# Masking the padded S5 and query inputs on VectorE as they leave the bank, with the constants sent at other places

**Trace summary.** One profiled execution on the slowest core, in us unless ns is written; L12 is line 12 of the kernel. 1 busy time (PEld: TensorE's weight loads), 2 busy tenths in 40 slices (PEclk: granted clock), 3 DMA queues, 4 the chain that ended last, 5 costly groups with the idle time before them and its releaser, 6 DMA issues.

```text
span 343.8 us, 4360 instructions; the slowest of 8 cores (332.4 to 343.8 us)
## 1 busy us (share of the span) xinstructions
PE 289.4 (84%) x1338; PEld 144.7 (42%) x1338; DVE 162.7 (47%) x364; ACT 75.7 (22%) x148; POOL 44.7 (13%) x87
## 2 busy tenths in 40 slices
PE   8898799349999486793899999999899999859683
PEld 2233233044843152451658346455553433325452
DVE  4488888991484998933384562801322000000013
ACT  1734351056505042000310001314020210200001
POOL 0640001986030000020011200000000000000000
PEclk9999999859999969699579999999999999976997
DMA  6999999991789949999975979999999999999920
GB/s 137 316 347 340 333 334 313 324 323 39 217 216 305 332 162 283 334 319 322 333 270 173 331 256 279 352 323 357 315 312 337 325 336 328 328 313 340 347 94 31
DMA packets 28319, 97.78 MB, mean 284 GB/s; under 512 B 3285, under 2 KB 4383, under 8 KB 27274
## 3 DMA queue, kind: packets, MB, share of 16 engines
q1 hardware_dynamic: 22610, 81.21, 73.1%
q0 software_dynamic: 3520, 12.85, 11.1%
q10 hardware_dynamic: 2168, 3.46, 3.2%
HBM read 96.72 MB, written 0.26 MB: 282 GB/s over the span
## 4 chain that ended last, share of the span: by engine, by line
PE 41%; DMA 30%; DVE 12%; issue 5%; SPq 4%; ACT 3%; ACTq 2%; POOL 1%; DVEq 0%; POOLq 0%
PE bank L1475 18%; DMA slot_rows<-in_w 11%; PE bank L1447 10%; DMA mod<-in_mod_first 9%; DMA slab_pair<-in_mod_late 8%; DMA negpad<-in_negpad 2%; DVE slab_pair L1076 2%; PE bank L1464 2%; SPq L552 2%; ACTq L791 2%; PE bank L1615 2%; SPq L544 1%; DVE cx L1153 1%; POOL uj L631 1%; PE bank L1539 1%
## 5 line engine op out<-in xcount | busy, mean ns | idle before, releaser
L1475 PE MATMUL bank<-slot_rows,h 128*64 128x512 f32 x224 | 52.0, 598 | 1.2 <-PE bank L1447 1.1
L1447 PE MATMUL bank<-slot_values,h 128*128 128x384 f32 x128 | 48.5, 538 | 0.0
L1076 DVE SCALAR_TENSOR_TENSOR slab_pair<-slab_pair,cfb 128x1024 f32<-128x1024 f32 x24 | 28.3, 1221 | 25.9 <-DMA slab_pair<-in_mod_late 25.9
L1464 PE MATMUL bank<-h,slot 128*128 128x512 f32 x80 | 37.4, 623 | 0.8 <-DMA slot<-in_mqk 0.8
L1447 PEld LDWEIGHTS bank<-slot_values,h 128*128 128x128 f32 x128 | 26.4, 211 | 19.1 <-issue 6.1
L1475 PE MATMUL bank<-slot_rows,a 128*64 128x256 f32 x176 | 25.5, 427 | 9.0 <-DMA slot_rows<-in_w 8.9
L1475 PEld LDWEIGHTS bank<-slot_rows,h 128*64 128x64 f32 x224 | 16.7, 136 | 31.9 <-issue 31.9
L1424 PE MATMUL bank<-h,slot 128*128 128x512 f32 x48 | 22.4, 605 | 4.5 <-ACT h L719 4.3
L1464 PEld LDWEIGHTS bank<-h,slot 128*128 128x128 f32 x80 | 15.6, 200 | 21.0 <-issue 20.9
L1475 PEld LDWEIGHTS bank<-slot_rows,a 128*64 128x64 f32 x176 | 14.0, 151 | 19.9 <-issue 17.5
L1076 DVE SCALAR_TENSOR_TENSOR mod<-mod,cfb 128x1024 f32<-128x1024 f32 x16 | 19.0, 1222 | 5.4 <-DMA mod<-in_mod_first 5.3
(11 more groups left out here) (267 smaller groups left out, 354.2 us busy)
## 6 DMA issues: line engine op xcount, KB each, us to landing
slot_rows<-in_w SPq DMA_DIRECT2D x54, 512.0 KB, 18.5
slot_rows<-in_w_in SPq DMA_DIRECT2D x24, 512.0 KB, 14.2
slab_pair<-in_mod_late POOLq DMA_DIRECT2D x12, 1024.0 KB, 12.1
mod<-in_mod_first SPq DMA_DIRECT2D x8, 1024.0 KB, 24.0
slot_gate_query<-in_w SPq DMA_DIRECT2D x16, 384.0 KB, 16.7
slab<-in_mod_late SPq DMA_DIRECT2D x8, 512.0 KB, 17.5
slot_rows<-in_up SPq DMA_DIRECT2D x8, 512.0 KB, 7.8
slot_rows<-in_out SPq DMA_DIRECT2D x8, 512.0 KB, 14.8
```

The source lines that it names most:

```text
L1076: return V.scalar_tensor_tensor(out=src, in0=src, scalar=1.0, in1=cfb[:], op0=ALU.mult, op1=ALU.mult, accum_out=modc[:, i:i + 1])
L1447: ins = mm(ps[step_bank(s)][:, 0:MW], h[:, k, i * P:(i + 1) * P], unit_view(u)[:, k % VK], start=(k == 0), stop=(k == KB - 1))
L1464: ins = mm(ps[step_bank(s)][:], unit_view(u)[:, k], h[:, k], start=(k == 0), stop=(k == KB - 1))
L1475: ins = mm(ps[bank][TOK * e:TOK * e + TOK, 0:n], tokens, unit_view(u)[:, e, c0:c0 + n], start=first, stop=last)
```

**Timings so far.**

- median time of 3 runs: 346.44 us (345.74 to 355.93)
- profiled execution: time, span of its slowest core: 345.36 us, 343.8 us
- TensorE / VectorE / ScalarE / GpSimd busy: 84% / 47% / 22% / 13%
- read from HBM: 96.72 MB, 282 GB/s over the span
- angle table on VectorE: 58.2 to 68.6 us
- a 128x512 VectorE product that reads a bank (L1024 to L1027): 0.68 us
- window step ("mqk", 2) on TensorE (L1464): from 76.5 us, 7.0 us
- S5 input products on TensorE (L1549): from 89.1 us
- first rotation on VectorE (L1024): from 91.3 us
- second rotation on VectorE (L1024): from 110.6 us

**Task.**

```python
h = _rmsnorm(x, norm1_g) * (1.0 + sc1) + sh1          # sh1, sc1: silu(c) @ mod_w
z = h @ w_in + b_in                                   # u, m_qk, m_v, ..., gates
y_s5 = _s5(s5_u, ...)                                 # scan over time of B u
cx = silu(_causal_conv(m_qk, conv_w, conv_b))         # queries and keys of the mLSTM
merged = g_s5 * y_s5 @ w_up_s5 + g_m * y_m @ w_up_mlstm + g_f * y_f @ w_up_fox
x = x + g1 * (merged @ w_out)
```

**Patch.** VectorE adds the bias and multiplies by the mask in one instruction, straight from the bank, for both u blocks and the three m_qk blocks; ScalarE's evacuations and GpSimd's products of them are gone. vmask and negpad are sent in pass 1 of the h loop, const and selp in pass 3, mofq in pass 5, instead of after it. ScalarE places B before it sends u. The five new instructions stand among the B blocks and slabs of VectorE; the S5 input products go before the lag kernels on TensorE, and GpSimd clears hkr at its start.

```diff
@@ GpSimd
+            G.memset(hkr[:], 0.0).then_inc(s_ones, 1)
...
-            G.memset(hkr[:], 0.0)
-            pool.wait_ge(s_mask, 32)
-            for i in range(2):
-                pool.wait_ge(s_ev, STEPS.index(("u", i)) + 1)
-                G.tensor_tensor(uj[:, i], uj[:, i], vmask[:].rearrange("p (c j) -> p j c", j=CH),
-                                ALU.mult).then_inc(s_um, 1)
...
-            for i in range(3):
-                pool.wait_ge(s_ev, STEPS.index(("mqk", i)) + 1)
-                G.tensor_tensor(mqk[:, i], mqk[:, i], vmask[:], ALU.mult).then_inc(s_cm, 1)
@@ ScalarE
-            act.dma_start(const[:], t_in["const"]).then_inc(s_cst, 16)
-            act.dma_start(vmask[:], t_in["vmask"]).then_inc(s_mask, 16)
-            act.dma_start(selp[:], t_in["selp"]).then_inc(s_cst, 16)
-            act.dma_start(negpad[:], t_in["negpad"]).then_inc(s_mask, 16)
-            act.dma_start(mofq[:], t_in["mofq_bias"]).then_inc(s_mfb, 16)
+                if k == 1:
+                    act.dma_start(vmask[:], t_in["vmask"]).then_inc(s_mask, 16)
+                    act.dma_start(negpad[:], t_in["negpad"]).then_inc(s_mask, 16)
+                if k == 3:
+                    act.dma_start(const[:], t_in["const"]).then_inc(s_cst, 16)
+                    act.dma_start(selp[:], t_in["selp"]).then_inc(s_cst, 16)
+                if k == 5:
+                    act.dma_start(mofq[:], t_in["mofq_bias"]).then_inc(s_mfb, 16)
...
-            evac(0)
-            evac(1)
-            evac(2)
-
+            place_b(3)
+            place_b(2)
+            place_b(1)
+            place_b(0)
             act.wait_ge(s_um, 2)
...
-            place_b(3)
-            place_b(2)
-            place_b(1)
-            place_b(0)
-            evac(3)
...
             place_lags()
-            evac(4)
             evac(5)
@@ VectorE
+            def masked_out(s):
+                kind, i = STEPS[s]
+                dve.wait_ge(w_mm, DONE[STEPS[s]])
+                if s == 0:
+                    dve.wait_ge(s_h, KB)
+                    dve.wait_ge(s_mask, 32)
+                if kind == "u":
+                    V.scalar_tensor_tensor(out=uj[:, i], in0=ps[step_bank(s)][:].rearrange("p (c j) -> p j c", j=CH),
+                                           scalar=vec[:, V_U + i:V_U + i + 1],
+                                           in1=vmask[:].rearrange("p (c j) -> p j c", j=CH), op0=ALU.add,
+                                           op1=ALU.mult).then_inc(s_um, 1)
+                else:
+                    V.scalar_tensor_tensor(out=mqk[:, i], in0=ps[step_bank(s)][:],
+                                           scalar=vec[:, V_MQK + i:V_MQK + i + 1], in1=vmask[:], op0=ALU.add,
+                                           op1=ALU.mult).then_inc(s_um, 1)
...
             b_block(3)
+            masked_out(0)
+            masked_out(1)
             b_block(2)
             b_block(1)
             b_block(0)
+            masked_out(2)
             angle_table()
-            slabs(0, NFIRST_SLABS)
+            masked_out(3)
+            slabs(0, 6)
+            masked_out(4)
+            slabs(6, NFIRST_SLABS)
@@ TensorE
                 if s == 4:
-                    s5_lags()
                     s5_in(0)
                     s5_in(1)
+                    s5_lags()
```

More of the change, by code:

```diff
@@ L88 @@
 NFULL = 9
+NMASKED = 5
 OWNS = [("mf", k) for k in range(KB)] + [("g", KB * b + k) for b in range(3) for k in range(KB)]
@@ L384, in build @@
         s_apow = sem("s5_powers")
-        s_um = sem("s5_u_masked")
+        s_um = sem("masked_step_out")
         s_u4 = [sem(f"s5_u_by_chunk_position{i}") for i in range(2)]
@@ L419, in build @@
         s_slabd = sem("slab_added")
-        s_cm = sem("conv_input_masked")
         s_conv = sem("conv_ready")
@@ L739, in evac @@
                 src = ps[step_bank(s)]
[L740 to L746, removed]
+                if kind == "f":
                     A(fparts[:], src[:], ACT.Copy).then_inc(s_ev, 1)
@@ L764, in place_lags @@
                 act.wait_ge(s_km, 1)
+                act.wait_ge(s_ones, 3)
                 for rows in range(CH):
@@ L1143, in slabs @@
                     add_slab(q)
+            def masked_out(s):
[13 more added lines that the diff above has]
+                                           op1=ALU.mult).then_inc(s_um, 1)
             def conv(i):
-                dve.wait_ge(s_cm, i + 1)
+                dve.wait_ge(s_um, 3 + i)
                 def wc(tap):
@@ L1434, in bank_free @@
                     pe.wait_ge(s_vev, b - NFULL + 1)
+                elif b >= NMASKED:
+                    pe.wait_ge(s_ev, b - NMASKED + 1)
                 else:
-                    pe.wait_ge(s_ev, b + 1)
+                    pe.wait_ge(s_um, b + 1)
             def window(s):
@@ L1468, in gather_gate_rows @@
                 pe.wait_ge(s_cst, 32)
-                pe.wait_ge(s_ev, 6)
+                pe.wait_ge(s_ev, 1)
                 mm(ps[step_bank(5)][0:GROWS, :], gathers, fparts[:], start=True, stop=True).then_inc(s_fgm, 1)
@@ L1535, in s5_lags @@
                 pe.wait_ge(s_bpad, 4)
-                pe.wait_ge(s_ev, NFIRST)
+                pe.wait_ge(s_um, NFIRST)
                 for i in range(NS5):
@@ L1646, in fox_scores @@
                     pe.wait_ge(s_qb, 1)
-                    pe.wait_ge(s_ev, NFULL)
+                    pe.wait_ge(s_ev, NFULL - NMASKED)
                     pe.wait_ge(s_mp, 2)
```

**Effect.** The kernel now needs 3.6% less time.

The changed kernel took 333.69 us (median of 4 runs, 332.06 to 335.53); on the same chip the ratio of its time to that of the kernel before is 0.964, with a 95% interval of 0.959 to 0.969. The forecast was 337 us, between 330 and 342. The profiled execution took 333.32 us, with a span of 331.8 us. Ratios rest on undisturbed runs alone: two of the four of the kernel before (345.74 and 346.44 us; the others took 352.74 and 355.93 us), one of the four with all five constants alone sent early, and in two experiments too few for a ratio, of which only medians and traces are used.

A forecast was written before the change was run, and what follows sets the result against it. The prediction held that one chain behind late masks idles TensorE and the transfers, and that transfers limit from there on. Of 11.9 us lost, 3 stay and 9 are gained: 346.4 - 9, about 337 us, between 330 and 342.

The forecast's parts named there:

- the head of the chain: Before the B transposes: masks sent after the last h block land at 58.5 us, holding u's masking, its reordering and B.
- the idle transfer engines: Three stretches of 8 us where transfers are busy only 0.39, 0.62 and 0.50: 11.9 us of lost transfer time.
- Its opening: Where the change acts, no engine is at its limit; TensorE idles 10.0 us and resumes B transposes at 73.1 us.
- The fused instruction: Both u blocks masked by about 55 us, in two VectorE instructions near 0.7 us each.
- The delay ahead of the transposes: Second query block ends about 2 us later than before; TensorE reaches the transposes at about 64 us, 9 us earlier.
- the delay of the h loop: About 0.6 MB of constants sent among the modulation weights the h loop awaits: an estimated 1 to 2 us added.
- The slab pairs: First slab pair, no longer behind the third query block's mask, sent near 75 us into the idle transfer stretch.
- The recovered transfer time: Of the 11.9 us of transfer time lost, 3 stay and 9 are gained; VectorE's S5 chain would allow 12.
- later losses: After the idle transfer stretch, later waits keep their length, so the 9 us gain stays whole.
- the forecast's sum: Whole kernel: 346.4 - 9 is about 337 us, from 11.9 us of lost transfer time with 3 staying.

**Why the prediction was right, and where it was off.**

**The main cause is the landing of two small transfers.** In the kernel before, vmask and negpad were sent after the last block of h, at 48.5 and 49.9 us, and landed at 58.5 us; GpSimd's mask of u, the reordering of u, the placing of B and TensorE's transposes all stood behind them, and TensorE idled 10.0 us. The changed kernel sends them at 30.4 and 30.7 us. Sending only these two transfers that early, in pass 1 of the h loop, with nothing else changed, gave a ratio of 0.978 (336.89 us beside 344.43 us); the whole change, timed again on the same chip, gave 0.980 (337.46 us). On another chip, the whole change with its constants sent late again kept only 0.994. So on the chip where both were timed the early masks are enough. Without them the rest gives 0.6%, though not as a fair price of the rest: in that run VectorE's fused instruction waited for the masks, and TensorE stood 7.65 us for the bank that it had not yet emptied. In the runs of the result, where the whole change gave 0.964, the masks were not sent early alone; whether the rest adds something there is not shown.

**The path was read rightly.** The prediction named the late masks as the head of the chain, and the idle transfer engines between 74 and 98 us as the place where the time is won. The time lost there fell from 11.9 to 1.8 us. Its opening, that no engine is at its limit where the change acts, was too broad: TensorE idled 10.0 us before 73.1 us, but from 74 to 98 us it was busy for all of the 24 us. What TensorE did was late: SyncE's queue waited up to 19.8 us for its third query block to free a weight slot, and 8.9 us at most after the change. More bytes in the idle stretch were no cure: with the first slab pairs alone sent 13.8 us earlier the idle time moved behind 98 us, and the ratio was 0.997.

**The fused instruction was mis-sized.** Masking u on VectorE was reckoned at about 0.7 us per block, from a 128x512 product that reads a bank in 0.68 us. It took 1.11 us per block, while the same operation on the m_qk blocks took 0.75 us; the u instruction reads bank and mask with a stride of four elements, the other one straight. That the stride is the reason was not tried by itself. A stride on the bank alone cost ScalarE nothing: in the kernel before it emptied the u banks, with the same stride, in 0.68 us each, and an m_qk bank in 0.69 us. The tiles u and m_qk of the changed kernel (minimum/median/maximum in ns):

```profile
L1132 DVE SCALAR_TENSOR_TENSOR uj<-bank,vec,vmask x2: 1097/1106/1115, 54.8 to 55.8; 128x512 f32<-128x512 f32 x2
```

```profile
L1137 DVE SCALAR_TENSOR_TENSOR mqk<-bank,vec,vmask x3: 745/746/751, 61.5 to 77.7; 128x512 f32<-128x512 f32 x3
```

**The delay ahead of the transposes was under-sized.** The forecast had the second query block end about 2 us later than before and the transposes at about 64 us, 9 us earlier. The block ended 4.9 us later, and the transposes came at 68.0 us, 5.1 us earlier. The forecast's 64 us also left out a piece of TensorE's own work: in the kernel before a gate and query piece of 2.16 us followed the block, until 63.1 us, so that 2 us later would have been 65 us. In the kernel before, ScalarE emptied the banks of u at 50.8 and 51.4 us, and the next query block waited 0.8 us for its weights. In the changed kernel VectorE empties them, behind its coefficients and the first B block, at 54.8 and 55.8 us, so TensorE stands 3.07 us; the block behind that wait then took 8.80 us for 16 matmuls instead of 7.11 us, at a granted clock of 0.79 in 58 to 66 us. With the delay of the h loop, 1.0 us, these make the 4.9 us. With the masks alone sent early and ScalarE emptying the banks, TensorE waited 1.1 us there, for weights, the block took 7.10 us and the transposes came at 64.9 us. Emptying and masking in one instruction ties the freeing of the bank to the arrival of the mask and to VectorE's queue.

**The slab pairs counted for less than was thought.** They were to be sent near 75 us; they were sent at 82.3 us, because GpSimd's small products for the powers had first to end. They did land before VectorE came to them, and the second rotation began at 94.4 us instead of 110.6. On the chip where both were timed it began at 94.6 us in the changed kernel and at 101.0 us with the masks alone sent early. But the S5 sum on TensorE stands behind other steps of its program: there it began at 114.6 us without a wait in the changed kernel, and at 111.9 us, after a wait of 1.55 us, with the masks alone. Of the 6.4 us nothing arrives. The new order of the S5 work even had a price: ScalarE places the lag kernels later, and TensorE waited 1.0 us for that in the changed kernel, 2.3 us when it was timed again. In 74 to 98 us the transfers lost 5.5 us with the masks alone and 2.9 us in the changed kernel timed beside it, and the two took the same time (the column before the last is the DMA share; masks alone first):

```profile
74.00:98.00 24.00, 24.00 (x127) 12.96 (x127) 15.96 (x36) 5.56 (x13) 10.16 (x12) 0.95 0.77 236
```

```profile
74.00:98.00 24.00, 21.68 (x114) 12.37 (x113) 22.93 (x51) 7.09 (x14) 8.85 (x14) 0.88 0.88 265
```

The pairs alone, sent early in the kernel before, gave 0.997.

**The recovered transfer time was a little under-sized.** The sum was 9 us: 3 of the 11.9 us were to stay idle, and later losses were to keep their length. 1.8 us stayed, and in 98 to 146 us the loss fell from 5.0 to 1.9 us, because the S5 sum, which opens a group of weight slots, came 10.2 us earlier. After 146 us the loss grew by 0.7 us. So the trace's gain is 12 us.

**TensorE gained more than the kernel, which bears out that the transfers limit.** Behind the transposes it was 4.1 us ahead of the kernel before (a query step at 92.53 us, not 96.58). At the S5 sum a wait of 6.03 us for the second rotation, which the forecast's sum did not name, was gone, and it was 10.2 us ahead. The clock gave some more: the step behind that sum took 7.13 us where it had taken 9.00 us, at a granted clock of 1.00 in 98 to 122 us against 0.74 in 122 to 146 us of the kernel before, and the transposes took 1.97 us in place of 3.52 us, at a granted clock of 1.00 in 66 to 74 us, where it had been 0.51 while TensorE was almost idle. Near 272 us TensorE was 15.4 us ahead. There it met the transfers: it now waited for weights where it had not, and of the 15.4 us 11.9 were left at the next group, 12.0 in the span. Before, and after:

```profile
287.37 5.33 PE L1475 MATMUL bank<-slot_gate_query,h 128*64 128x384 f32 x32
...
299.69 0.65 PE L1475 MATMUL bank<-slot_rows,a 128*64 128x256 f32 x4 [0.45 <-DMA slot_rows<-in_w]
```

```profile
271.94 4.68 PE L1479 MATMUL bank<-slot_gate_query,h 128*64 128x384 f32 x28
277.11 0.87 PE L1479 MATMUL bank<-slot_gate_query,h 128*64 128x384 f32 x4 [0.49 <-DMA slot_gate_query<-in_w]
...
287.82 0.65 PE L1479 MATMUL bank<-slot_rows,a 128*64 128x256 f32 x4 [0.49 <-DMA slot_rows<-in_w]
```

**The number fits better than its parts, and that is partly luck.** The transposes came 4 us later and the slab pairs 7 us later than forecast, which was too hopeful; less transfer time stayed idle and a second stretch gained 3.1 us, which was too careful. When the same program was timed again beside the masks alone it gained 7 us, not 12; no trace of the kernel before was taken there, so why the two differ is open.

**The delay of the h loop was about right.** The constants were said to cost 1 to 2 us; TensorE's last group of products for the first blocks began at 49.83 us instead of 48.86 us, 1.0 us later.

**What to carry to other kernels.**

When a chain in the middle of a kernel begins with a small constant's landing, send the constant earlier before rewriting the work behind it: here 276 KB moved ahead in ScalarE's queue gave, on the chip where both were timed, all that the whole change did. Before a product is fused into the emptying of a bank, ask which of its operands arrives last and what the engine has queued in front of it, since the bank now waits for both. And ask of every stage that is made earlier whether its consumer's program has reached it yet: beside the early masks alone the second rotation came 6.4 us sooner, and its consumer could use none of it.

**What the runs showed of the hardware that was not expected.**

GpSimd and VectorE slow each other much more than the busy shares suggest. The timeline of GpSimd in the kernel before, on products of 8 columns:

```profile
75.73 1.01 POOL L592 TENSOR_TENSOR powers<-sp 128x8 f32<-128x8 f32 x1
...
78.37 0.21 POOL L592 TENSOR_TENSOR powers<-sp 128x8 f32<-128x8 f32 x1
```

While VectorE summed slabs, until 77.8 us, such a product took up to 1.01 us; after that 0.21 us. It goes the other way too: during GpSimd's mask of u one step of the angle table on VectorE took 1.83 us, and in the changed kernel, with no mask on GpSimd, 0.69 us. The mask itself took 2.08 us per block there, and 1.54 us when it was sent early and met other work.

```profile
59.56 1.83 DVE L952 TENSOR_SCALAR tab_c<-tab_c 128x1024 f32<-128x1024 f32 x1
```

```profile
63.45 0.69 DVE L932 TENSOR_SCALAR tab_c<-tab_c 128x1024 f32<-128x1024 f32 x1
```

The Trainium skill, SBUF — State Buffer, section "Who interferes with whom", says that a VectorE instruction with two SBUF inputs contends with a GpSimd instruction that reads SBUF. The traces agree: beside slab sums of 1.22 us, which read two SBUF inputs, such a product took 1.01 us instead of 0.21 us. The same section says of VectorE's two-port modes that whoever issues first gets the shared pair of ports for the whole instruction; in which mode a step ran is shown by no run here. GpSimd's powers, behind which the slab pairs are sent, are a run of such products; that they would have ended sooner with VectorE idle was not tried.

The kernel before took 356.33 us on one chip (median of 19 runs) and 344.43 us on another (7 runs), at granted clocks near 0.86 and 0.90 (mean of all cores and runs). The gain differed too: the same change gave 0.964 in the runs of the result and 0.980 on the second of these chips, with intervals that do not meet (0.959 to 0.969, 0.975 to 0.984), while the mean granted clock of the changed kernel's slowest core was 0.938 and 0.901. That the clock is the reason for the gain's difference is not shown.
